# A hybrid RG-LRU and mLSTM block: the RG-LRU convolution on GpSimd in float32, gate matmuls among the chunk steps

**Profiler page.** One profiled execution on the slowest core, in us unless ns is written; L12 is line 12 of the kernel. 1 busy time (PEld: TensorE's weight loads), 2 busy tenths in 40 slices (PEclk: granted clock), 3 DMA queues, 4 the chain that ended last, 5 costly groups with the idle time before them and its releaser, 6 DMA issues.

```text
span 1740.2 us, 27779 instructions; the slowest of 8 cores (1724.9 to 1740.2 us)
## 1 busy us (share of the span) xinstructions
PE 1552.9 (89%) x8800; PEld 814.6 (47%) x8800; DVE 1052.0 (60%) x2356; ACT 1039.7 (60%) x1725; POOL 471.5 (27%) x1066
## 2 busy tenths in 40 slices
PE   1877799998999889999999989998999989999695
PEld 0444454454455445554455544554455544455342
DVE  1455656665666675666766666566756665666632
ACT  2666656665666755776566666666556665566511
POOL 5333233223222222222411232222312233220202
PEclk9888889998999999999999999999999999999898
DMA  9956548765634354442844345442744337342654
GB/s 150 218 111 150 127 92 194 179 179 170 218 118 137 110 187 158 140 121 77 268 121 133 129 148 193 127 127 85 233 150 144 101 119 223 115 128 83 226 152 145
DMA packets 130632, 260.52 MB, mean 150 GB/s; under 512 B 16312, under 2 KB 16696, under 8 KB 130488
## 3 DMA queue, kind: packets, MB, share of 16 engines
q1 hardware_dynamic: 115784, 235.65, 42.3%
q0 software_dynamic: 14704, 23.09, 9.1%
HBM read 244.02 MB, written 37.75 MB: 162 GB/s over the span
## 4 chain that ended last, share of the span: by engine, by line
PE 59%; DVE 20%; ACT 7%; issue 6%; DMA 4%; POOL 2%; SPq 1%; DVEq 0%; POOLq 0%; ACTq 0%
PE ps L560 57%; DVE s_hh L77 4%; DVE s_a2s L66 2%; DVE s_scm L74 2%; DVE s_Cst L74 2%; DMA s_ring<-wbf 2%; ACT L63 2%; DMA wbf<-s_ring 1%; DVE s_ymT L66 1%; ACT s_a2s L63 1%; DVE s_to_ L74 1%; DMA s_xt<-x 1%; SPq L87 1%; DVE s_hh L74 1%; PE ps L647 1%
## 5 line engine op out<-in xcount | busy, mean ns | idle before, releaser
L560 PE MATMUL ps<-s_xnT,s_ring 128*128 128x512 bf16 x3072 | 709.3, 382 | 6.9 <-DVE s_scm L74 4.9
L560 PEld LDWEIGHTS ps<-s_xnT,s_ring 128*128 128x128 bf16 x3072 | 300.4, 99 | 356.0 <-issue 26.1
L63 ACT ACT_TABLE_LOAD x107 | 137.3, 1283 | 62.2 <-PE ps L560 59.7
L63 ACT ACTIVATE s_trm<-ps 128x512 f32<-128x512 f32 x128 | 75.5, 594 | 147.1 <-PE ps L560 147.1
L560 PE MATMUL ps<-s_ring,s_yT 128*128 128x512 bf16 x512 | 130.0, 410 | 22.6 <-DMA s_ring<-wbf 20.8
L66 POOL TENSOR_TENSOR s_rs<-s_epsv,s_neghalf 128x4 f32<-128x4 f32 x32 | 32.6, 1020 | 401.5 <-DVE s_epsv L74 401.5
L63 ACT ACTIVATE s_hn<-s_to_,s_nmr,s_rs 128x256 bf16<-128x256 f32 x128 | 66.3, 588 | 114.4 <-DVE s_nmr L74 114.4
L74 DVE SCALAR_TENSOR_TENSOR s_hh<-ps,s_hh 128x512 f32<-128x512 f32 x64 | 44.1, 690 | 148.1 <-ACT s_tz L63 148.1
L560 PE MATMUL ps<-s_ring,s_xnT 128*128 128x256 bf16 x1024 | 132.6, 287 | 0.0
L71 POOL TENSOR_SCALAR s_scm<-s_c,s_pv 128x512 f32<-128x512 f32 x64 | 44.3, 692 | 300.2 <-DVE s_ymT L66 300.2
L560 PE MATMUL ps<-s_ymT,s_ring 128*128 128x512 bf16 x512 | 120.9, 379 | 5.0 <-DVE s_scm L74 2.7
(11 more groups left out here) (141 smaller groups left out, 2655.3 us busy)
## 6 DMA issues: line engine op xcount, KB each, us to landing
s_ring<-wbf SPq DMA_DIRECT2D x624, 256.0 KB, 3.2
s_xt<-x SPq DMA_DIRECT2D x63, 512.0 KB, 4.4
s_ring<-wbig POOLq DMA_DIRECT2D x80, 256.0 KB, 7.2
wbf<-s_ring SPq DMA_DIRECT2D x80, 256.0 KB, 5.6
out<-s_xt SPq DMA_DIRECT2D x32, 512.0 KB, 5.7
s_yT<-wqkv POOLq DMA_DIRECT2D x2, 512.0 KB, 15.5
s_obuf<-x SPq DMA_DIRECT2D x1, 512.0 KB, 12.1
s_wv<-wqkv POOLq DMA_DIRECT2D x1, 512.0 KB, 22.0
```

The source lines that it names most:

```text
L63: return self.on(self.eng.activation(out, in_, func, **kw))
L560: return q.on(eng.matmul(out, lhsT, rhs, start=start, stop=stop))
```

**Starting point.**

- time, median of 3 runs (lowest to highest): 1745.85 us (1743.22 to 1747.26)
- time of the profiled execution: 1741.76 us
- its span, slowest core (all cores): 1740.2 us (1724.9 to 1740.2)
- busy: TensorE, VectorE, ScalarE, GpSimd: 1552.9, 1052.0, 1039.7, 471.5 us
- TensorE busy between 830 and 1154 us: 308.2 of 324.0 us
- chain that ended last: TensorE, VectorE, ScalarE, issue, DMA, GpSimd: 59%, 20%, 7%, 6%, 4%, 2%
- granted TensorE clock, mean of the slowest core: 0.959

**Computes.**

```python
xn = rms_norm(x, g_pre)
r_x, r_z, m_x, m_z, m_o, m_i, m_f, gate_r, gate_m = split(xn @ w_in)
u = causal_dwconv(r_x, rg_conv_w, rg_conv_b)             # 4 taps, each channel by itself
r = sigmoid(headwise(u, rg_w_a) + rg_b_a); i = sigmoid(headwise(u, rg_w_x) + rg_b_x)
log_a = -8 * r * softplus(-rg_lambda)
h_r = scan(h = exp(log_a) * h + sqrt(1 - exp(2 * log_a)) * (i * u))
y_r = h_r * silu(r_z)
c = silu(causal_dwconv(m_x, ml_conv_w, ml_conv_b))       # 4 taps
h_m = mlstm_chunkwise(q(c), k(c), v(m_x), m_i, logsigmoid(m_f))   # 4 heads, chunks of 128 tokens
y_m = (groupnorm(sigmoid(m_o) * h_m) + ml_skip * c) * silu(m_z)
y = sigmoid(gate_r) * (y_r @ w_branch_r) + sigmoid(gate_m) * (y_m @ w_branch_m)
out = x + rms_norm(y @ w_out, g_post)
```

**Patch.**

- The RG-LRU projection is copied to `rx32` in float32. GpSimd computes the convolution from it: one scaling with the bias, then three times a scaling into `tr` and an addition. The matrices `dgR` and their matmuls are gone.
- ScalarE makes the bfloat16 copy in a step of its own (RU). RU and RG of the two blocks stand ahead of and after the second chunk step; the exponentials (RE, before RA) follow the later chunk steps.
- 10, 10 and 9 merge groups go into the first three periods of a tile and 3 into the fourth, in place of 11, 11 and 10. `NYR` and `NYM` are 14. The recurrence writes `ti` instead of `hh`.
- From the second tile the gate rows of the mLSTM lie in `c32` and `xs` instead of `trm` and `y1`.
- The scaling of the sums of squares (X1, WM) moves from VectorE to GpSimd.
- Each ring slot of a load of several slots has waits of its own. At the start SyncE loads `wif`, GpSimd issues four weight loads ahead of the first rows' norms and the rest after the fourth, and builds the first diagonals behind the X steps.

```diff
-NYR = 12
-NYM = 12
+NYR = 14
+NYM = 14
...
-    if h < 3 and t > 0:
+    if t > 0:
         merge = [(k, t - 1, d, 0) for d in range(KC) for k in ("GM", "GR", "BM", "BR")]
...
+        counts = ((1, 0, 1, 1, 1, 2, 1, 1, 1, 1), (1, 1, 1, 1, 1, 1, 1, 1, 1, 1),
+                  (1, 1, 1, 1, 1, 1, 1, 1, 1, 0), (0, 1, 1, 1, 0, 0, 0, 0, 0, 0))
...
     yield ("MZ", t, h, 0)
+    yield ("MZ", t, h, 1)
+    yield ("SC", t, h, 0)
     yield ("RC", t, h, 0)
-    yield ("MZ", t, h, 1)
     yield ("RC", t, h, 1)
-    yield ("SC", t, h, 0)
...
-    yield ("RG", t, h, 0)
     yield from gaps[2]
-    yield ("RG", t, h, 1)
...
-    yield ("RA", t, h, 0)
...
     yield from gaps[5]
+    yield ("RU", t, h, 0)
+    yield ("RG", t, h, 0)
     for s in range(1, NSUB):
         yield ("LC", t, h, s)
         yield ("L0", t, h, s)
         yield ("L2", t, h, s - 1)
+        if s > 1:
+            yield ("RE", t, h, s - 2)
+        if s == 2:
+            yield ("RA", t, h, 0)
         yield from gaps[5 + s]
+        if s == 1:
+            yield ("RU", t, h, 1)
+            yield ("RG", t, h, 1)
...
+    def gate_rows(t):
+        if t == 0:
+            return trm[0:4, 0, :], y1[0:4, :], trm[0:4, 1, :]
+        return c32[0:4, 0, :], xs[0:4, :].bitcast(F32), c32[0:4, 1, :]
...
-        waits = []
...
+        waits = [[] for _ in range(w)]
...
-                for jj in range(4):
-                    inst = mm(b, dgR[:, s, jj, :], rxb[:, s, jj:jj + T], jj == 0, jj == 3)
...
-                q.act(ubf[:, s, :], bank(BANK["ru", n]), AF.Identity, bias=pv[:, PV_RCB, c:c + 1]).then_inc(a_u, 1)
...
-                q.act(u32[:, s, :], bank(BANK["ru", n]), AF.Identity, bias=pv[:, PV_RCB, c:c + 1]).then_inc(a_u, 1)
+                q.act(ubf[:, s, :], u32[:, s, :], AF.Copy).then_inc(a_u, 1)
...
-                q.cp(rxb[:, s, 3:3 + T], bank(BANK["rx", n])).then_inc(v_rxb, 1)
+                q.cp(rx32[:, s, 3:3 + T], bank(BANK["rx", n])).then_inc(v_rx, 1)
...
+                q.ts(ms[:, s:s + 1], ss[:, s:s + 1], 1.0 / D, EPS, ALU.mult, ALU.add).then_inc(p_ms, 1)
...
+            elif st == "RC":
...
+                q.wait_ge(a_a, 2 * (n - 2) + 2)
+                q.ts(u32[:, s, :], rx32[:, s, 3:3 + T], pv[:, PV_RCW + 3, c:c + 1], pv[:, PV_RCB, c:c + 1],
+                     ALU.mult, ALU.add).then_inc(p_u, 1)
+                for jj in range(3):
+                    q.wait_ge(p_u, 7 * n + 1 + 2 * jj)
+                    q.ts(tr[:, s, :], rx32[:, s, jj:jj + T], pv[:, PV_RCW + jj, c:c + 1], 0.0,
+                         ALU.mult, ALU.add).then_inc(p_u, 1)
+                    q.wait_ge(p_u, 7 * n + 2 + 2 * jj)
+                    q.tt(u32[:, s, :], u32[:, s, :], tr[:, s, :], ALU.add).then_inc(p_u, 1)
```

More of the change, by code:

```diff
@@ L105, in gap_steps @@
     gaps = [[] for _ in range(10)]
-    if h < 3 and t > 0:
+    if t > 0:
         merge = [(k, t - 1, d, 0) for d in range(KC) for k in ("GM", "GR", "BM", "BR")]
-        share = merge[11 * h:11 * h + 11]
-        for gap, n in zip(gaps, ((2, 0, 1, 1, 1, 2, 1, 1, 1, 1), (1, 1, 1, 1, 1, 2, 1, 1, 1, 1),
-                                 (1, 1, 1, 1, 1, 1, 1, 1, 1, 1))[h]):
+        counts = ((1, 0, 1, 1, 1, 2, 1, 1, 1, 1), (1, 1, 1, 1, 1, 1, 1, 1, 1, 1),
+                  (1, 1, 1, 1, 1, 1, 1, 1, 1, 0), (0, 1, 1, 1, 0, 0, 0, 0, 0, 0))
+        done = sum(sum(c) for c in counts[:h])
+        for gap, n in zip(gaps, counts[h]):
             for _ in range(n):
-                gap.append(share.pop(0))
+                gap.append(merge[done])
+                done += 1
     if h in (1, 2) and t < NT - 1:
@@ L116, in gap_steps @@
         gaps[0] += [("X1", n, 0, a)]
[L117 to L121, removed]
+        gaps[3] += [("X2", n, 0, a)]
+        gaps[4] += [("X3", n, 0, a), ("X1", n, 0, b)]
+        gaps[6] += [("X2", n, 0, b)]
+        gaps[8] += [("X3", n, 0, b)]
     if h == 3 and t < NT - 1:
@@ L214, in steps @@
 def steps(NT):
-    yield ("DM", -1, 3, 0)
-    yield ("DR", -1, 3, 0)
     yield ("X1", 0, 0, 0)
@@ L223, in steps @@
         yield ("X3", 0, 0, s)
+    yield ("DM", -1, 3, 0)
+    yield ("DR", -1, 3, 0)
     prev = None
@@ L308, in build @@
     wif = sb("wif", [128, 8, 36], BF16)
-    dgR = sb("dgR", [128, 2, 4, 128], BF16)
     dgM = sb("dgM", [128, 2, 4, 128], BF16)
-    rxb = sb("rxb", [128, 2, 3 + T], BF16)
+    rx32 = sb("rx32", [128, 2, 3 + T])
     mxb = sb("mxb", [128, 2, 3 + T], BF16)
-    hisR = sb("hisR", [128, KC, 3], BF16)
+    hisR = sb("hisR", [128, KC, 3])
     hisM = sb("hisM", [128, KC, 3], BF16)
@@ L323, in build @@
     a2s = sb("a2s", [128, 2, T])
-    hh = sb("hh", [128, 2, T])
     tz = sb("tz", [128, 2, T])
@@ L364, in build @@
     wkT = yT[:, 4:8, :].rearrange("p a (b c) -> p (a b) c", b=2)
-    g_lf, g_B, g_A = trm[0:4, 0, :], y1[0:4, :], trm[0:4, 1, :]
+    def gate_rows(t):
+        if t == 0:
+            return trm[0:4, 0, :], y1[0:4, :], trm[0:4, 1, :]
+        return c32[0:4, 0, :], xs[0:4, :].bitcast(F32), c32[0:4, 1, :]
+    wif32 = szm[:, 0, 0:64].rearrange("p (a b) -> p a b", b=8)
     ps = es.enter_context(nc.psum_tensor("ps", [128, 8, 512], F32))
@@ L389, in build @@
     st_out = [sem("st_out0"), sem("st_out1")]
-    pe_xT, pe_if, pe_gt, pe_rx, pe_ru, pe_rg, pe_rz = [
-        sem(n) for n in ("pe_xT", "pe_if", "pe_gt", "pe_rx", "pe_ru", "pe_rg", "pe_rz")]
+    pe_xT, pe_if, pe_gt, pe_rx, pe_rg, pe_rz = [
+        sem(n) for n in ("pe_xT", "pe_if", "pe_gt", "pe_rx", "pe_rg", "pe_rz")]
     pe_mx, pe_mc, pe_mz, pe_q, pe_qw, pe_kb, pe_vv, pe_mo = [
@@ L401, in build @@
         sem(n) for n in ("a_c", "a_cb", "a_mz", "a_q", "a_v", "a_to", "a_C", "a_hn", "a_tf", "a_ss2")]
-    v_set, v_ms, v_xnT, v_gst, v_g, v_gx, v_rh, v_wt, v_rxb, v_u, v_b, v_hs, v_hh, v_yr = [
-        sem(n) for n in ("v_set", "v_ms", "v_xnT", "v_gst", "v_g", "v_gx", "v_rh", "v_wt", "v_rxb", "v_u", "v_b",
+    v_set, v_xnT, v_gst, v_g, v_gx, v_rh, v_wt, v_rx, v_u, v_b, v_hs, v_hh, v_yr = [
+        sem(n) for n in ("v_set", "v_xnT", "v_gst", "v_g", "v_gx", "v_rh", "v_wt", "v_rx", "v_u", "v_b",
                          "v_hs", "v_hh", "v_yr")]
@@ L408, in build @@
                          "v_t1", "v_ym")]
[L409 to L413, removed]
+    v_y1, v_y2, v_yT, v_ob = [sem(n) for n in ("v_y1", "v_y2", "v_yT", "v_ob")]
+    p_set, p_rstd, p_u, p_hoR, p_hiR, p_dgM, p_hoM, p_hiM, p_c0, p_h0, p_scm, p_rs, p_ms, p_m2, p_rs2, p_out, p_wif = [
+        sem(n) for n in ("p_set", "p_rstd", "p_u", "p_hoR", "p_hiR", "p_dgM", "p_hoM", "p_hiM", "p_c0", "p_h0",
+                         "p_scm", "p_rs", "p_ms", "p_m2", "p_rs2", "p_out", "p_wif")]
     ROUND = (0, 1, 2, 3, 6)
@@ L448, in build @@
         elif st == "RX":
-            groups.append((("rx", n), [(v_rxb, n + 1)]))
-        elif st == "RC":
-            groups.append((("ru", n), [(a_u, 2 * n + 2)]))
+            groups.append((("rx", n), [(v_rx, n + 1)]))
         elif st == "RG":
@@ L495, in build @@
         pos += w
-        waits = []
-        for k in range(slot, slot + w):
-            if held[k] is not None:
-                svs, last_use = held[k]
-                at = max(at, last_use)
[L501 to L504, removed]
+        waits = [[] for _ in range(w)]
+        when = []
+        for k in range(w):
+            if held[slot + k] is not None:
+                svs, last_use = held[slot + k]
+                at = max(at, last_use)
+                waits[k] += svs
+            if not first:
+                waits[k].append(STORED[kind, c + k])
+                at = max(at, STORE_STEP[kind, c])
+            when.append(at)
         last = {"MO": ("MO", t, i, 1), "WO": ("WO", t, i + 1, s)}.get(st, (st, t, i, s))
@@ L519, in build @@
             STORE_STEP[kind, c] = x
-        where = at + 4 if first and at >= 0 else at
-        assert where < x
-        LOADS_AT.setdefault((where, first), []).append((st, t, i, s, waits))
+        for k in range(w):
+            where = when[k] + 4 if first and when[k] >= 0 else when[k]
+            assert where < x
+            LOADS_AT.setdefault((where, first), []).append((st, t, i, s, k, waits[k]))
     def slot_of(st, t, i, s):
@@ L577, in tensor_program @@
             ns = 4 * g + s
+            g_lf, g_B, g_A = gate_rows(t)
             tsl = slice(s * 128, (s + 1) * 128)
@@ L591, in tensor_program @@
             elif st == "GA":
-                q.wait_ge(ld_wif, 32)
+                q.wait_ge(p_wif, 2)
                 q.wait_ge(v_xnT, 4 * t + 4)
@@ L706, in tensor_program @@
                 proj(empty_bank("rx", n), st, t, i, s, xn).then_inc(pe_rx, 1)
[L707 to L711, removed]
-                for jj in range(4):
-                    inst = mm(b, dgR[:, s, jj, :], rxb[:, s, jj:jj + T], jj == 0, jj == 3)
-                inst.then_inc(pe_ru, 1)
             elif st == "RG":
@@ L717, in tensor_program @@
                 q.wait_ge(ld_wx, 16)
-                q.wait_ge(a_u, 2 * n + 2)
+                q.wait_ge(a_u, n + 1)
                 c = 2 * i + s
```

(119 more changed lines are left out.)

**Outcome.** Change in run time: +5.2%.

The changed kernel takes 1839.59 us (median of 4 runs) against 1746.55 us before (with a fourth run added to the three above): the ratio is 1.0523, with a 95% interval of 1.0488 to 1.0557. The profiled execution took 1839.07 us, its span is 1837.5 us.

What follows compares the result with a forecast made beforehand. TensorE was taken to bound the kernel's middle; gains of 65.8 + 16.6 + 20.8 = 103 us, two thirds taken as 66 to 68 us, gave 1678 us, range 1638 to 1728.

Steps and rivals of the forecast that it cites:

- TensorE bounds the middle: Between 830 and 1154 us TensorE is busy 95%; removing the convolution's 256 matmuls, 65.8 us, should save time almost one for one.
- The convolution stays off the path if it ends before the gate matmuls: On GpSimd, two blocks and the skip scaling take 14.0 us of a 22.7 us window per period, leaving about 8.7 us.
- 6.3 us per block, 402 us in all: GpSimd's estimated time for four scalings and three additions of 128x512 float32 per column block, over 64 blocks.
- 16.6 us at the start: Longest wait of the first rows behind GpSimd's weight issues and diagonals, counted as a gain because they no longer queue there.
- 20.8 us of waits for reloaded weights: TensorE's waits for the ring, counted as a gain from loading the output weights slot by slot.
- The way to the slower side: Float32 operations double beside busy VectorE; gates stall some 4 us in 32 periods, 128 us; about 1790 us; slower: chance 0.08.
- Two thirds of a ceiling of 103 us: Share of the summed gains expected, 66 to 68 us, because of DVE's 20% of the chain and each period's recurrence.

**Why the prediction was wrong.**

**The main cause of the slowdown is the order of work on the two engines that took the convolution over, not the convolution.** GpSimd's 15 us of convolution per period were put ahead of the two norms of the next tile's rows, and ScalarE's bfloat16 copies of the result right ahead of the gate matmuls that read them. Moving the first norm ahead of the convolution took 61 us off, moving the copies earlier 65 us, both together 120.5 us (1719.09 us), and moving the work on the next diagonals behind the second norm another 45 us (1674.45 us). That last kernel, with its orders mended, does all the work of the changed one (1839.59 us) and is 4.3% faster than the kernel before.

- **TensorE bounds the middle, so 65.8 us of its matmuls should come off.** Held only with the orders mended: there a steady tile (the third to the seventh) takes 191.2 us against 201.9 before, and TensorE is busy in it for 181.0 us against 189.8 (core 3 against core 0, whose records hold all matmuls). The 10.7 us are about the 8.2 us of convolution matmuls in a tile (65.8 over 8 tiles) and the 2.6 us of waits for reloaded weights (20.8 over 8); no run separates them from the other parts of the change. In the change as made a steady tile takes 215.9 us, and TensorE's idle time in it went from 12.0 to 27.9 us.
- **The convolution stays off the path if it ends before the gate matmuls.** This is the step that failed. It asked about one reader of the result and one deadline. The deadline was met: on the core shown the convolution of all 64 blocks was done before ScalarE copied it, by 1.4 us at least and 12.8 in the median. Two things were not asked: who stands behind the convolution in GpSimd's queue (a norm whose input was ready at 967.6 us started at 982.4), and whether the copy between the convolution and the gates has room in ScalarE's order (a block done at 975.1 us was copied at 990.34). ScalarE waited 131.0 us for the norm, against 21.6 before, and TensorE 87.2 us for the copies. The first of these could be foreseen from the new list of steps and the trace of before: the norm started 3.3 us after the last skip scaling (`s_scm`), and an estimated 12.6 us were put between.
- **6.3 us per block, 402 us in all.** Measured 7.4 and 475.2 us, 18% more. The mis-size did not matter: the 1674.45 us kernel has the same convolution, 475.7 us.
- **16.6 us at the start.** The second period began 14.0 us earlier (71.3 against 85.3 us), near the forecast. It did not last: from there to the third tile even the best order takes 13.6 us longer than before (369.8 against 356.2 us). TensorE waits 32.7 us for ScalarE's copies in that stretch and 7.0 us for a first load of weights, waits that the kernel before does not have; what holds them up was not tested.
- **20.8 us of waits for reloaded weights.** Gone, as forecast; the matmuls of the output projection now wait a like amount for VectorE's work on the output buffer (22.1 us).
- **The way to the slower side** was float32 work that takes twice as long, and gates that stall for 128 us. Right that the gates stall, wrong in the reason: an addition took 1.42 us in the mean where 1.17 were estimated, and the result lay ready when the gates waited.
- **Two thirds of a ceiling of 103 us.** No measurement stood behind the two thirds (they are 69 us, not 66 to 68; and 128 us less such gains would have given some 1806 us for the slower side, not 1790). That the 1674.45 us kernel lies near the forecast of 1678 is therefore partly luck: its gain at the start is used up by the third tile.

TensorE's clock is a part of the loss, and a consequence of it. The mean granted clock on the slowest core, between its two levels, went from 0.959 to 0.931 of the higher one and is 0.956 in the 1674.45 us kernel. In a steady tile of the change as made TensorE is busy for 188.0 us at a mean of 0.95, and with the orders mended the same matmuls take 181.0 us at 0.99 (core 3 of both). So of the 24.8 us between the two about 7 are slower matmuls (those of 256 columns on the normed rows lasted 307 ns, against 287 before and 279 with the orders mended) and about 18 are idle time. Since only orders differ, the lower clock came with the idle time.

The Trainium skill, on its page "TensorE: Matmul & The Clock Gate", in the section "Architectural detail: the array is 16× 32×32, not 1× 128×128", says of the other engines' queues: "ACT/DVE are strict FIFO; GPSIMD is per-Q7 strict FIFO". The trace agrees: a 0.57 us norm factor waited 15 us with its input ready, and two edits of GpSimd's order alone moved 61 and 45 us.

**What to carry to other kernels.**

When work moves to an idle engine, list what stands behind it in that engine's queue and who waits for that, not only when the moved result is needed: short operations that feed another engine go ahead of the long one. A conversion between the producer and TensorE wants a step of distance from the matmuls that read it, or TensorE waits for it however early the producer was done; here one chunk step of distance took that wait from 87.2 to 15.8 us. And price removed TensorE work at its full worth only in periods that no other engine holds up.

**What the runs showed of the hardware.**

In the changed kernel GpSimd's 128x512 float32 additions took 1.27 us in the median but 1.42 in the mean. The timeline of the changed kernel shows the long ones beside VectorE operations with two inputs in SBUF:

```profile
968.01 0.79 DVE L66 TENSOR_TENSOR s_yT<-s_y,s_trm 128x512 bf16<-128x512 f32 x1
968.34 1.58 POOL L66 TENSOR_TENSOR s_u<-s_u,s_tr 128x512 f32<-128x512 f32 x1
...
970.72 0.69 DVE L74 SCALAR_TENSOR_TENSOR s_yrT<-s_tz,s_ti 128x512 bf16<-128x512 f32 x1
970.79 1.74 POOL L66 TENSOR_TENSOR s_u<-s_u,s_tr 128x512 f32<-128x512 f32 x1
...
976.74 1.27 POOL L66 TENSOR_TENSOR s_u<-s_u,s_tr 128x512 f32<-128x512 f32 x1
```

1.58 and 1.74 us stand beside such operations, 1.27 us where none overlaps. Of the 192 additions the 111 that overlap none took 1.26 to 1.28 us, and the other 81 took 1.64 us in the mean. On VectorE the mean of the `s_yT` additions rose from 694 to 767 ns. The Trainium skill, page "SBUF — State Buffer", section "Who interferes with whom", says: "A DVE instruction with two SBUF inputs contends with a GpSimd instruction that reads SBUF"; the trace agrees.
